# A hybrid RG-LRU and mLSTM block on 8 cores: normalized heads transposed by DMA instead of TensorE, with the order around them changed

## Chip, cores and metric

One Trainium2 chip, 8 cores, each with two of the 16 sequences (4096 tokens of 1024 channels). The cores share nothing but the weights that they read. The metric is the device time of the slowest core in microseconds, the median of the runs.

## What is computed

A decoder block on float32 input x of (16, 2048, 1024). The core of the reference:

```python
xn = rms_norm(x, g_pre); proj = xn @ w_in          # r_x r_z m_x m_z m_o m_i m_f gate_r gate_m
u   = causal_dwconv(r_x);  h_r = rg_lru(u, headwise(u, w_a) + b_a, headwise(u, w_x) + b_x, lam)
y_r = h_r * silu(r_z)
c = silu(causal_dwconv(m_x)); q, k = headwise(c, w_q), headwise(c, w_k) / 16; v = headwise(m_x, w_v)
h_m = sigmoid(m_o) * mlstm_chunkwise(q, k, v, i_pre, logf)     # 4 heads of 256, chunks of 128
h_m = (h_m - mu) * rsqrt(var + EPS) * ml_norm_g + ml_skip * c  # normalized per token and head
y_m = h_m * silu(m_z)
y = sigmoid(gate_r) * (y_r @ w_branch_r) + sigmoid(gate_m) * (y_m @ w_branch_m)
return x + rms_norm(y @ w_out, g_post)
```

In mlstm_chunkwise each chunk gives numerators (its own scores times values, plus query times the state carried in) and then an update of the state with an outer product of keys and values.

## The kernel before

Each core goes through 8 tiles of 512 tokens (T, t = 0 to 7), and in each tile through 4 phases (h = 0 to 3), one for each mLSTM head of 256 channels and the 256 RG-LRU channels of the same number: P = 4t + h, 32 phases. In a phase the 512 tokens fall into 4 chunks (sub). Activations lie with channels on the partitions, except where the mLSTM needs tokens on the partitions: output gates, numerators and their normalization (`to_`, `hn`).

Every engine has its own instruction list, written out by hand in one function for each engine with the same helpers, and every dependence is a semaphore. TensorE writes into 6 PSUM banks in rotation (`fill`, L312, NROT = 6) and waits until the bank's last reader has emptied it; banks 6 and 7 (BDC) take the state products. The merge of tile t-1 (gates `gr`, `gm`, branch products `br`, `bm`, 32 items) is dealt out over the 11 gaps of phases h = 0 to 2 of tile t (L261, `gap(P, g)`), and its 8 output products `("o", t-1, sub, half)` over gaps of phase h = 3 (GAPS_OUT, L31). Each engine works on an item at the same gap.

What the change touches, in the order of a phase P:

- TensorE (L551 on): `values` (L394), `queries` (L404, waits for the bf16 copy `cbf` of the convolved input), `keys` (L415: 8 transposes of `cbf` into a bank, which ScalarE copies to `cb`, L775), gap 0, `heads_back(P-1)` (L423: 8 transposes of the normalized heads `hn` of the phase before, 128x128 each, into a bank), `rg_gates` (L431), gap 1, `step_a(P, 0)` (L452: scores, then the state's outer product into banks 6 and 7), `out_gates(P, 0)` (L441), gap 2, `step_b(P, 0)` (L471: masked scores times values, L479, and queries times state, L483), gap 3, `step_a(P, 1)`, `out_gates(P, 1)`, gap 4, `step_b(P, 1)`, and so on; at the end the convolution of the next phase (`m_conv`, L383), the second half of m_z, and gap 10. In h = 0 and 1 the rows of the next x tile are transposed after gaps 6 and 10 (`x_rows`, L338).
- ScalarE (L836 on): `heads_scale(P-1)` (L748: writes `hn`, 4 activations), `values` (L755), `queries` (L768), `keys` (L775), `state_read(P, 0)` (L787: state to bf16), gap 0, `rg_tanh` (L697), gap 1, `rg_tanh`, `out_gates(P, 0)` (L781), gap 2, `rg_decay` (L719), `state_read(P, 1)`. In an output item it squares the bank into a scrap tile `sqj` with a row sum (L816).
- VectorE (L1167 on): gap 0, `heads_out(P-1)` (L1097: 2 fused multiply-adds from the transposed bank into `c32`, L1103, and 2 products into `ymT`, L1113, the input of `bm`), gap 1, `rg_input(P, 0)` (L1002), `step_a(P, 0)` (L1041: scores times mask to `smT`), `state(P, 0)` (L1049), `rg_input(P, 1)`, gap 2, `step_b(P, 0)` (L1066), gap 3, `step_a(P, 1)`, `state(P, 1)`, and so on; at the end `heads_norm` (L1078), gap 9, `heads_shift` (L1091, bias for `heads_scale`), gap 10, `r_conv(P+1, 1)` (L993, 3 fused multiply-adds), and the last output sums or `x_turn` (L930, empties the bank of `x_rows`). In h = 3 it also prepares the decays of the next tile (`gate_peaks`, L960, `gate_shift`, L965).
- GpSimd (L1431 on): near the end `heads_root(P)` (L1368), gap 9 (for an output item three small operations, L1387 to L1392), `c_cast` (L1349: writes `cbf`), `u_cast` (L1343), gap 10, then `c_skip` (L1355) of the next phase.
- SyncE (L1482 on) issues the transfers in order: weight blocks of 256 KB into two rings of 8 slots (`feed_h` for projections, `feed_g` for the merge), input rows, residual rows and output rows. A feed waits until TensorE has used the slot's last block.

The one line with which `hn` becomes a transposed bank:

```python
i = E.do(e.transpose(bank_bf(b)[:, e2 * 512 + sub * 128:e2 * 512 + (sub + 1) * 128], hn[:, sub, e2 * 128:(e2 + 1) * 128], ident[:]))
```

## Time and profile before

| | |
|---|---|
| time of 3 runs | 1538.21, 1539.37, 1541.38 us; median 1539.37 |
| the profiled execution | 1538.17 us, of which the span of the slowest core is 1536.4 us |
| spans of the 8 cores | 1530.2 to 1536.4 us |
| busy | TensorE 93%, VectorE 65%, ScalarE 66%, GpSimd 27% |
| DMA queues, share of the 16 engines' span | SyncE's queue 47.6%, GpSimd's 10.8% |

How to read it: a busy share is the union of an engine's instructions over the span. The profile's length of a TensorE instruction runs from its start to its last result; the next one starts long before that, so a group's cost on the engine is the distance from its start to the start of the next group. The last column of a timeline row, in brackets, is the idle time ahead of the instruction and what ended it.

### The profile page before, as it was taken

To read this page: it belongs to the slowest core of one execution; us is meant where nothing else is said; L and a number is where in the kernel's file an instruction comes from. 1 tells how busy PE (TensorE), PEld (TensorE's weight loads), DVE (VectorE), ACT (ScalarE), POOL (GpSimd) and SP (SyncE) were. 2 spreads that over 40 slices of the span, in tenths; PEclk is the share of its full clock that TensorE was granted. 3 is DMA by queue.
4 is the path that set the end of the run, shared out by engine and by line. 5 is a ranking of instruction groups with operands and counts; after the bars stand their busy time and mean duration, and the time that the engine had idled before them with its cause. 6 is when DMAs were issued, how large, how long until landed. Compare 5 with 4: busy or idle time off the path is not lost.

```text
span 1536.4 us, 24786 instructions; the slowest of 8 cores (1530.2 to 1536.4 us)
## 1 busy us (share of the span) xinstructions
PE 1434.8 (93%) x8192; PEld 761.4 (50%) x8192; DVE 997.8 (65%) x1851; ACT 1019.1 (66%) x1687; POOL 412.0 (27%) x765
## 2 busy tenths in 40 slices
PE   4878899999999999999999999999999999999897
PEld 2444455554555555555555445555455555555443
DVE  2665866577665876667766686658766576666623
ACT  4776777676677767767776667767677776656512
POOL 4532333323212222212322221222322123222112
PEclk9898999999999999999999999999999999999999
DMA  9976699875744365452853537444664436445374
...
DMA packets 119502, 243.60 MB, mean 159 GB/s; under 512 B 13264, under 2 KB 13776, under 8 KB 119376
## 3 DMA queue, kind: packets, MB, share of 16 engines
q1 hardware_dynamic: 106608, 218.87, 47.6%
q0 software_dynamic: 12768, 23.15, 10.8%
...
## 4 chain that ended last, share of the span: by engine, by line
PE 71%; DVE 10%; ACT 8%; POOL 5%; issue 4%; DMA 2%; DVEq 0%; POOLq 0%; SPq 0%; ACTq 0%
PE ps L335 22%; PE ps L490 13%; PE ps L504 13%; PE ps L449 6%; PE ps L514 4%; DVE s_u L1000 3%; PE ps L391 2%; PE ps L468 1%; POOL s_cbf L1353 1%; PE ps L483 1%; POOL s_rs L1373 1%; ACT s_sqj L816 1%; PE ps L412 1%; PE ps L356 1%; ACT s_hn L753 1%
## 5 line engine op out<-in xcount | busy, mean ns | idle before, releaser
L335 PE MATMUL ps<-s_xnT,s_ringH 128*128 128x512 bf16 x2048 | 473.2, 379 | 1.3 <-DVE s_to_ L1071 1.3
L335 PEld LDWEIGHTS ps<-s_xnT,s_ringH 128*128 128x128 bf16 x2048 | 198.1, 98 | 221.2 <-DVE s_to_ L1071 3.9
L490 PE MATMUL ps<-s_xnT,s_ringG 128*128 128x512 bf16 x1024 | 243.3, 381 | 12.1 <-DVE s_xnT L936 10.0
L1381 POOL TENSOR_TENSOR s_yT<-s_ty 128x512 bf16<-128x512 f32 x64 | 83.8, 1309 | 339.7 <-DVE s_ty L1125 339.7
L808 ACT ACTIVATE s_trm<-ps 128x512 f32<-128x512 f32 x128 | 76.7, 599 | 134.5 <-PE ps L490 134.5
L490 PEld LDWEIGHTS ps<-s_xnT,s_ringG 128*128 128x128 bf16 x1024 | 98.8, 98 | 120.8 <-DVE s_xnT L936 11.0
L1000 DVE SCALAR_TENSOR_TENSOR s_u<-s_rxf,s_pv,s_u 128x512 f32<-128x512 f32 x192 | 147.8, 770 | 4.5
L1347 POOL CAST s_ubf<-s_u 128x512 bf16<-128x512 f32 x64 | 39.4, 616 | 347.4 <-DVE s_u L1000 347.4
L740 ACT ACTIVATE s_szm<-ps 128x512 f32<-128x512 f32 x64 | 38.2, 597 | 137.2 <-PE ps L335 137.2
L449 PE MATMUL ps<-s_ringH,s_xnT 128*128 128x256 bf16 x1024 | 125.5, 277 | 0.0
L514 PE MATMUL ps<-s_ringG,s_yT 128*128 128x512 bf16 x512 | 118.9, 382 | 4.1 <-DVE s_ty L1144 2.6
L504 PE MATMUL ps<-s_ymT,s_ringG 128*128 128x512 bf16 x512 | 121.1, 379 | 0.2 <-DVE s_ymT L1113 0.2
L504 PE MATMUL ps<-s_yrT,s_ringG 128*128 128x512 bf16 x512 | 121.3, 380 | 0.0
L449 PEld LDWEIGHTS ps<-s_ringH,s_xnT 128*128 128x128 bf16 x1024 | 101.1, 99 | 14.1 <-issue 0.3
L1064 DVE SCALAR_TENSOR_TENSOR s_Cst<-s_Cst,s_gcol,ps 128x514 f32<-128x514 f32 x112 | 83.2, 743 | 25.1 <-ACT s_Cbf L796 24.7
L1125 DVE SCALAR_TENSOR_TENSOR s_ty<-s_trm,ps 128x512 f32<-128x512 f32 x64 | 44.0, 687 | 84.8 <-PE ps L504 84.7
L1123 DVE SCALAR_TENSOR_TENSOR s_ty<-s_trm,ps 128x512 f32<-128x512 f32 x64 | 44.0, 687 | 82.7 <-PE ps L504 75.6
L796 ACT ACTIVATE s_Cbf<-s_Cst,s_gcol 128x514 bf16<-128x514 f32 x120 | 87.1, 726 | 1.7 <-DVE s_Cst L1059 1.4
L735 ACT ACTIVATE ps<-ps 128x512 f32<-128x512 f32 x64 | 37.3, 582 | 73.2 <-PE ps L335 72.9
L1071 DVE SCALAR_TENSOR_TENSOR s_to_<-s_to_,ps 128x257 f32<-128x257 f32 x128 | 53.5, 418 | 49.6 <-PE ps L483 43.3
L514 PEld LDWEIGHTS ps<-s_ringG,s_yT 128*128 128x128 bf16 x512 | 49.8, 98 | 59.2 <-DVE s_ty L1144 3.0
L504 PEld LDWEIGHTS ps<-s_ymT,s_ringG 128*128 128x128 bf16 x512 | 49.8, 98 | 56.5 <-DVE s_ymT L1113 0.8
...
## 6 DMA issues: line engine op xcount, KB each, us to landing
s_ringH<-wbf SPq DMA_DIRECT2D x280, 256.0 KB, 2.8
s_ringG<-wbf SPq DMA_DIRECT2D x280, 256.0 KB, 2.8
...
s_ringH<-wbig POOLq DMA_DIRECT2D x40, 256.0 KB, 6.3
wbf<-s_ringH SPq DMA_DIRECT2D x40, 256.0 KB, 5.9
s_ringG<-wbig POOLq DMA_DIRECT2D x40, 256.0 KB, 8.9
wbf<-s_ringG SPq DMA_DIRECT2D x40, 256.0 KB, 8.5
```

The lines of the kernel that those rows point to most:

```text
L335: i = E.do(e.matmul(bank(b), ringH[:, s, k, :], xnT[:, tb, k, :], start=k == 0, stop=k == KC - 1))
L449: i = E.do(e.matmul(bank(b)[:, s2 * 256:(s2 + 1) * 256].rearrange("p (a c) -> p a c", a=2), xnT[:, tb, k, t0:t0 + 128], ringH[:, s:s + 2, ...
L490: i = E.do(e.matmul(bank(b), ringG[:, s, k, :], xnT[:, it[1] % 3, k, :], start=k == 0, stop=k == KC - 1))
L504: i = E.do(e.matmul(bank(b), ringG[:, s, k, :], y[:, t % 2, k, :], start=k == 0, stop=k == KC - 1))
L514: i = E.do(e.matmul(bank(b).rearrange("p (a c) -> p a c", a=4), yT[:, k, sub * 128:(sub + 1) * 128], ringG[:, s - 3:s + 1, k, :], start=k ...
L796: E.do(e.activation(Cbf[:, sub % 2, :, 0:257], Cst[:, h, :, 0:257], AF.Copy, scale=gcol[:, t % 2, 32 + sub * 4 + h:33 + sub * 4 + h])).the ...
L808: E.do(e.activation(trm[:, g, :], bank(b), AF.Tanh, scale=0.5)).then_inc(emptied[b], 1)
L1000: E.do(e.scalar_tensor_tensor(u32[:, p2, :], rxf[:, p2, jj:jj + T], pv[:, PV_RCW + jj, c:c + 1], u32[:, p2, :], ALU.mult, ALU.add)).then_i ...
L1064: E.do(e.scalar_tensor_tensor(Cst[:, h, :, 0:257], Cst[:, h, :, 0:257], gcol[:, t % 2, 32 + sub * 4 + h:33 + sub * 4 + h], dc, ALU.mult, A ...
L1071: E.do(e.scalar_tensor_tensor(to_[:, sub, 0:257], to_[:, sub, 0:257], 1.0, bank(b)[:, 128:385], ALU.add, ALU.mult)).then_inc(emptied[b], 1)
L1123: E.do(e.scalar_tensor_tensor(t1m, trm[:, 0, :], 1.0, bank(b), ALU.add, ALU.mult)).then_inc(emptied[b], 1)
L1381: E.do(e.tensor_tensor(yT[:, j, :], t1m, y2, ALU.add)).then_inc(sem("y_up"), 1)
```

## The change

The normalized heads of phases 8 to 30 are transposed by a DMA that SyncE issues, from `hn` into a new SBUF tile `hT`, in place of 8 TensorE transposes. ScalarE's `heads_scale` of these phases moves behind `state_read(P, 0)`, VectorE's `heads_out` behind `step_b(P, 0)` and the state update, and `r_conv(P+1, 1)` ahead of `heads_shift` and gap 10. The first state product of a phase (from phase 4 on) moves behind its first numerators on TensorE and VectorE; `outer` is the second half of the old `step_a` and directly follows `step_a` for chunks 1 to 3. The last output item moves from gap 9 to gap 10 on every engine. The merge items go in the order gr0 br0 gm0, then gr(j+1) bm(j) br(j+1) gm(j+1), at last bm7. Key transposes stay on TensorE with the bank's columns laid out another way. The scrap tile `sqj` goes (its 1 KB per partition makes room for `hT`), and some residual and input rows are loaded one or two gaps earlier. The diff, cut to its core (unchanged lines between are marked by "..."):

```diff
@@ -23,13 +23,23 @@
 LAG = 4
+TURN = 8
...
 GAPS_MERGE = [(0, g) for g in range(11)] + [(1, g) for g in range(11)] + [(2, g) for g in range(11) if g != 4]
-GAPS_OUT = (2, 3, 5, 6, 7, 8, 9, 9)
+GAPS_OUT = (2, 3, 5, 6, 7, 8, 9, 10)
...
+
+def merge_order(t):
+
+    order = [("gr", t, 0), ("br", t, 0), ("gm", t, 0)]
+    for j in range(7):
+        order += [("gr", t, j + 1), ("bm", t, j), ("br", t, j + 1), ("gm", t, j + 1)]
+    return order + [("bm", t, 7)]
@@ -190,11 +199,12 @@
     qT = sb("qT", [128, 2, T], BF16)
-    cb = sb("cb", [128, NSUB, 256], BF16)
+    cb = sb("cb", [128, 2, NSUB, 128], BF16)
...
     hn = sb("hn", [128, NSUB, 256], BF16)
+    hT = sb("hT", [128, NSUB, 2, 128], BF16)
@@ -248,8 +258,7 @@
     for t in range(NT):
-        for j in range(8):
-            g_uses += [(k, t, j) for k in ("gr", "br", "gm", "bm")]
+        g_uses += merge_order(t)
@@ -258,7 +267,7 @@
     for t in range(1, NT):
-        for (dh, g), it in zip(GAPS_MERGE, [(k, t - 1, j) for j in range(8) for k in ("gr", "br", "gm", "bm")]):
+        for (dh, g), it in zip(GAPS_MERGE, merge_order(t - 1)):
@@ -273,6 +282,9 @@
+
+    def heads_by_dma(P):
+        return TURN <= P < NP - 1
@@ -417,10 +429,12 @@
                 for kc in range(2):
-                    i = E.do(e.transpose(bank_bf(b)[:, sub * 256 + kc * 128:sub * 256 + (kc + 1) * 128], cbf[:, kc, sub * 128:(sub + 1) * 128], ident[:]))
+                    i = E.do(e.transpose(bank_bf(b)[:, kc * 512 + sub * 128:kc * 512 + (sub + 1) * 128], cbf[:, kc, sub * 128:(sub + 1) * 128], ident[:]))
...
         def heads_back(P):
+            if heads_by_dma(P):
+                return
@@ -458,14 +472,17 @@
+
+        def outer(P, sub):
             if not closes(P, sub):
-                for key in (("ct", P), ("v", P, sub // 2)):
-                    vb, vn = table.of[key]
-                    E.wait_ge(emptied[vb], vn)
+                vb, vn = table.of[("v", P, sub // 2)]
+                E.wait_ge(emptied[vb], vn)
+                vb, vn = table.of[("ct", P)]
+                E.wait_ge(emptied[vb], vn)
...
                 for kc in range(2):
-                    i = E.do(e.matmul(ps[:, BDC + kc, 0:257], cb[:, sub, kc * 128:(kc + 1) * 128], wva[:, sub, 0:257], start=True, stop=True))
+                    i = E.do(e.matmul(ps[:, BDC + kc, 0:257], cb[:, kc, sub, :], wva[:, sub, 0:257], start=True, stop=True))
@@ -573,11 +590,17 @@
                 step_a(P, 0)
+            if P < 4:
+                outer(P, 0)
+            if P > 0:
...
             step_b(P, 0)
+            if P >= 4:
+                outer(P, 0)
...
             step_a(P, 1)
+            outer(P, 1)
@@ -618,11 +643,10 @@
             x_next(P, 10)
-        for j in range(8):
-            for k in ("gr", "br", "gm", "bm"):
-                if j == 0 and k == "br":
-                    heads_back(NP - 1)
-                item((k, NT - 1, j))
+        for i, it in enumerate(merge_order(NT - 1)):
+            if i == 1:
+                heads_back(NP - 1)
+            item(it)
@@ -748,7 +772,10 @@
             if P > 0:
-                look(E, ("ht", P - 1))
+                if heads_by_dma(P - 1):
+                    E.wait_ge(sem("h_turned"), 16 * (P - TURN))
+                else:
+                    look(E, ("ht", P - 1))
@@ -812,8 +839,10 @@
                 E.wait_ge(sem("o_sq"), 2 * i + hf)
+                if sub == 0 and hf == 0 and t + 2 < NT:
+                    look(E, ("x", t + 2, NSUB - 1))
                 E.flush()
-                e.activation(sqj[:], bank(b), AF.Square, accum_out=ss2[:, sub % 2, hf:hf + 1]).then_inc(sem("o_sq"), 1)
+                e.activation(xs[:, 0:T], bank(b), AF.Square, accum_out=ss2[:, sub % 2, hf:hf + 1]).then_inc(sem("o_sq"), 1)
@@ -838,13 +867,16 @@
             if P > 0:
-                heads_scale(P - 1)
+                if not heads_by_dma(P - 1):
+                    heads_scale(P - 1)
...
             state_read(P, 0)
+            if heads_by_dma(P - 1):
+                heads_scale(P - 1)
@@ -897,12 +929,10 @@
             gap(P, 10)
-        item(("gr", NT - 1, 0))
-        heads_scale(NP - 1)
-        for j in range(8):
-            if j > 0:
-                item(("gr", NT - 1, j))
-            item(("gm", NT - 1, j))
+        for i, it in enumerate(merge_order(NT - 1)):
+            if i == 1:
+                heads_scale(NP - 1)
+            item(it)
@@ -1096,17 +1126,27 @@
             t, h = P // 4, P % 4
-            b = look(E, ("ht", P))
+            if heads_by_dma(P):
+                E.wait_ge(sem("h_turned"), 16 * (P - TURN + 1))
+            else:
+                b = look(E, ("ht", P))
...
                 E.wait_ge(sem("scm_up"), 2 * P + e2 + 1)
-                i = E.do(e.scalar_tensor_tensor(c32[:, P % 2, e2, :], bank_bf(b)[:, e2 * 512:(e2 + 1) * 512], pv[:, PV_MNG, c:c + 1], c32[:, P % 2, e2, :], ALU.mult, ALU.add))
-                i.then_inc(emptied[b] if e2 == 1 else sem("m_t1"), 1)
+                if heads_by_dma(P):
+                    c4 = c32[:, P % 2, e2, :].rearrange("p (s c) -> p s c", s=NSUB)
+                    i = E.do(e.scalar_tensor_tensor(c4, hT[:, :, e2, :], pv[:, PV_MNG, c:c + 1], c4, ALU.mult, ALU.add))
+                    i.then_inc(sem("h_read") if e2 == 1 else sem("m_t1"), 1)
+                else:
+                    i = E.do(e.scalar_tensor_tensor(c32[:, P % 2, e2, :], bank_bf(b)[:, e2 * 512:(e2 + 1) * 512], pv[:, PV_MNG, c:c + 1], c32[:, P % 2, e2, :], ALU.mult, ALU.add))
+                    i.then_inc(emptied[b] if e2 == 1 else sem("m_t1"), 1)
...
                 after(E, ("mz", P, e2))
-                if e2 == 1:
+                if e2 == 1 and heads_by_dma(P):
+                    E.wait_ge(sem("h_read"), P - TURN + 1)
+                elif e2 == 1:
@@ -1128,7 +1168,7 @@
-        def out_scale(t, sub):
+        def out_scale(t, sub, halves=(0, 1)):
@@ -1138,7 +1178,7 @@
                 E.wait_ge(sem("o_sum"), i - 1)
-            for hf in range(2):
+            for hf in halves:
@@ -1179,12 +1219,17 @@
             step_a(P, 0)
-            state(P, 0)
+            if P < 4:
+                state(P, 0)
...
             step_b(P, 0)
+            if P >= 4:
+                state(P, 0)
+            if heads_by_dma(P - 1):
+                heads_out(P - 1)
@@ -1237,22 +1282,23 @@
             if outs:
-                out_scale(t - 1, 3)
+                out_scale(t - 1, 3, (0,))
+            if Q < NP and heads_by_dma(P):
+                r_conv(Q, 1)
...
             gap(P, 10)
-            if Q < NP:
+            if Q < NP and not heads_by_dma(P):
...
             if outs:
+                out_scale(t - 1, 3, (1,))
...
                 x_turn(t + 1, 2 * h + 1)
-        item(("br", NT - 1, 0))
-        heads_out(NP - 1)
-        for j in range(8):
-            if j > 0:
-                item(("br", NT - 1, j))
-            item(("bm", NT - 1, j))
+        for i, it in enumerate(merge_order(NT - 1)):
+            if i == 2:
+                heads_out(NP - 1)
+            item(it)
@@ -1536,6 +1582,12 @@
+        def heads_turn(P):
+            E.wait_ge(sem("hn_up"), 4 * P + 4)
+            if P > TURN:
+                E.wait_ge(sem("h_read"), P - TURN)
+            E.do(e.dma_start_transpose(out=hT[:].rearrange("p s e c -> p (s e) c"), in_=hn[:].rearrange("p s c -> p (s c)"))).then_inc(sem("h_turned"), 16)
@@ -1565,6 +1617,8 @@
             gap(P, 1)
+            if heads_by_dma(P - 1):
+                heads_turn(P - 1)
@@ -1595,17 +1651,16 @@
             gap(P, 9)
+            if h == 2 and t > 0:
+                rows_in(("r", t - 1, 3))
+            if h == 3:
+                rows_in(("x", t + 2, 0))
...
                 rows_in(("x", t + 1, 3))
-            if h == 2 and t > 0:
-                rows_in(("r", t - 1, 2))
-                rows_in(("r", t - 1, 3))
-            if h == 3:
-                rows_in(("x", t + 2, 0))
```

Not shown: the same reordering of `outer` for chunks 2 and 3, `if P > 0` around VectorE's call of `heads_out(P - 1)` with `and not heads_by_dma(P - 1)`, the key copy's new axis names, and `rows_in(("r", t - 1, 2))`, now behind gap 8 of h = 2.

## Rows read from the trace of the kernel before

**Rows 1.** The page, part 1: busy time of each engine.

```profile
PE 1434.8 (93%) x8192; PEld 761.4 (50%) x8192; DVE 997.8 (65%) x1851; ACT 1019.1 (66%) x1687; POOL 412.0 (27%) x765
```

**Rows 2.** Timeline of TensorE, start of phase 16 (h = 0): start, us, operation, idle before.

```profile
740.21 1.02 PE L412 MATMUL ps<-s_cbf,s_wM 128*128 128x512 bf16 x4 [1.87 <-POOL s_cbf L1353]
...
741.51 1.89 PE L490 MATMUL ps<-s_xnT,s_ringG 128*128 128x512 bf16 x8
743.24 0.61 PE L428 MATMUL ps<-s_ident,s_hn 128*128 128x128 bf16 x8
743.69 0.38 PE L437 MATMUL ps<-s_ubf,s_wa 128*128 128x512 bf16 x1
```

**Rows 3.** Timeline of GpSimd, end of phase 15 (h = 3).

```profile
734.52 1.01 POOL L1373 TENSOR_TENSOR s_rs<-s_epsv,s_neghalf 128x4 f32<-128x4 f32 x1 [0.87 <-DVE s_epsv L1090]
...
736.66 1.00 POOL L1392 TENSOR_TENSOR s_rs<-s_ms,s_neghalf 128x1 f32<-128x1 f32 x1
737.61 2.45 POOL L1353 CAST s_cbf<-s_c 128x512 bf16<-128x512 f32 x2
```

**Rows 4.** Timelines of TensorE, VectorE and GpSimd around the start of phase 14 (h = 2).

```profile
652.03 1.90 PE L490 MATMUL ps<-s_xnT,s_ringG 128*128 128x512 bf16 x8 [1.66 <-DVE s_xnT L936]
...
648.52 2.32 DVE L1000 SCALAR_TENSOR_TENSOR s_u<-s_rxf,s_pv,s_u 128x512 f32<-128x512 f32 x3
650.76 1.22 DVE L936 TENSOR_TENSOR s_xnT<-ps,s_pv 128x1024 bf16<-128x1024 bf16 x1
...
644.57 1.18 POOL L1353 CAST s_cbf<-s_c 128x512 bf16<-128x512 f32 x2
```

**Rows 5.** Timeline of TensorE, phase 15 (h = 3), to its second numerators.

```profile
694.14 1.04 PE L401 MATMUL ps<-s_wv,s_mxb 128*128 128x256 bf16 x8
...
697.37 0.39 PE L439 MATMUL ps<-s_ubf,s_wx 128*128 128x512 bf16 x1 [0.22 <-ACT s_wva L764]
698.16 0.38 PE L437 MATMUL ps<-s_ubf,s_wa 128*128 128x512 bf16 x1 [0.40 <-POOL s_ubf L1347]
...
699.26 0.28 PE L459 MATMUL ps<-s_qT,s_cbf 128*128 128x128 bf16 x2 [0.51 <-ACT s_cb L779]
...
703.10 0.27 PE L479 MATMUL ps<-s_wva,s_smT 128*128 128x257 bf16 x1
...
707.66 0.40 PE L483 MATMUL ps<-s_Cbf,s_qT 128*128 128x257 bf16 x2 [0.15 <-ACT s_Cbf L796]
```

**Rows 6.** Timeline of ScalarE, start of phase 15 (h = 3).

```profile
693.80 2.07 ACT L753 ACTIVATE s_hn<-s_to_,s_nmr,s_rs 128x256 bf16<-128x256 f32 x4 [0.58 <-DVE s_nmr L1095]
695.78 1.54 ACT L764 ACTIVATE s_wva<-ps,s_gcol 128x256 bf16<-128x256 f32 x4
...
699.06 0.76 ACT L796 ACTIVATE s_Cbf<-s_Cst,s_gcol 128x514 bf16<-128x514 f32 x1
699.68 0.71 ACT L713 ACTIVATE s_tr<-ps,s_hba 128x512 f32<-128x512 f32 x1
...
701.96 0.66 ACT L785 ACTIVATE s_to_<-ps 128x512 f32<-128x512 f32 x1
```

**Rows 7.** Timeline of VectorE, start of phase 15 (h = 3).

```profile
697.26 1.40 DVE L1103 SCALAR_TENSOR_TENSOR s_c<-ps,s_pv,s_c 128x512 f32<-128x512 bf16 x2
698.58 1.81 DVE L1113 TENSOR_TENSOR s_ymT<-s_c,s_szm 128x512 bf16<-128x512 f32 x2
701.15 0.92 DVE L1006 SCALAR_TENSOR_TENSOR s_u<-s_ti,s_u 128x512 f32<-128x512 f32 x1 [0.76 <-ACT s_ti L717]
...
703.45 1.27 DVE L963 TENSOR_TENSOR_SCAN s_gl<-s_gA,s_Gext 4x512 f32<-4x512 f32 x1
...
705.70 0.26 DVE L1047 TENSOR_TENSOR s_smT<-ps,s_maskT 128x128 bf16<-128x128 f32 x1
```

**Rows 8.** The page, part 6, two transfers of 256 KB: median us to landing last.

```profile
s_ringH<-wbf SPq DMA_DIRECT2D x280, 256.0 KB, 2.8
...
wbf<-s_ringG SPq DMA_DIRECT2D x40, 256.0 KB, 8.5
```

9 lines of the change are left out of this document (6 added, 3 removed).

## The prediction, written before the changed kernel ran

> **What bounds the kernel now.** I read the busy shares first: TensorE has 1434.8 us of work in a span of 1536.4 us, no other engine is over two thirds [rows 1]. So time can come from three places only: TensorE work that goes, TensorE idle time that goes, and idle time that is made. Next I read TensorE's timeline from end to end and kept the rows with an idle time in brackets. From 200 us on, a tile has the same stalls every time, and all but the output's 0.5 us stand near the change. Two go at once by their place: 1.87 us ahead of the queries of h = 0, waiting for GpSimd's `cbf` [rows 2], six times (phases 8, 12, to 28); and 1.66 us ahead of gap 0 of h = 2, waiting for VectorE's `x_turn` [rows 4], five times in the phases that the DMA serves (10 to 26). The third is a group at the start of h = 3, 0.22 + 0.40 + 0.51 = 1.13 us [rows 5]. Last I read ScalarE and VectorE in h = 3, where they are densest [rows 6, 7]: which of them is late next decides what the change is worth.
>
> **Transposes off TensorE.** The profile gives 8 transposes 0.61 us, but that is first start to last result; the next group starts 0.45 us after them (743.24 to 743.69) [rows 2]. That is what 23 phases (8 to 30, used in 9 to 31) each give back, say 0.44 us: 10.1 us if nothing else is late. The bank that they filled goes too, so the rotation is one step looser in these phases.
>
> The Trainium skill ("VectorE: DVE Perf Modes", The three transpose paths) gives a 128x128 bf16 transpose 390 ns on TensorE. By that, 8 would give back 3.1 us a phase and 23 phases 72 us. The trace disagrees, 0.45 us for 8, since they follow each other in the array; the sum goes by the row.
>
> **Last output item to gap 10.** The cast waits in GpSimd's order behind `heads_root` (734.52, 1.01 us) and the three small operations of the last output item, which end at 737.66; `cbf` is done at 740.06 [rows 3]. With the item behind, the two casts start at about 735.5 and end by 738.0 even at 2.45 us. On TensorE the item's 1.73 us (the pitch of 8 full matmuls, 741.51 to 743.24 [rows 2]) come between the convolution and the queries, so the queries are due at 738.3, not earlier than now without the stall. All 1.87 us go: 6 x 1.87 = 11.2 us. VectorE's second half of that output waits for its square until 738.1 and then has only two sums ahead of the first merge product: hidden.
>
> **`r_conv` ahead of gap 10.** Now VectorE waits for the gap's matmuls, then does 2.24 us of `r_conv`, then `x_turn` until 651.98 [rows 4]. Moved, `r_conv` fills the wait, `x_turn` ends near 649.8, and gap 0 can start at 650.4: 5 x 1.66 = 8.3 us. It now runs beside GpSimd's casts, 1.18 us from 644.57 [rows 4]; were they to take 2.45 us as they do there [rows 3], `cbf` would be there at 647.0, and the queries are due at about 649.0 (650.37, the end of TensorE's work ahead of its wait, less 8 transposes and 4 matmuls). `heads_shift` is later by 2.2 us, which the later `heads_scale` covers.
>
> **`heads_scale` behind the keys, `heads_out` behind the state.** ScalarE's chain in h = 3 is now `heads_scale` 1.98 us from 693.80, then 3.90 us to 699.68 for values, queries, keys and state, then four tanh to 701.96 [rows 6]. After, the values can start only when their matmuls (694.14 [rows 5]) are through, at about 694.75; 3.9 us to 698.65, `heads_scale` to 700.65, the first tanh pair to 701.8, the second to 702.95, the gate to 703.5. So the three small stalls go, but TensorE, which could be at the first numerators at 703.10 - 1.13 - 0.44 = 701.5, waits for a mask product behind `rg_input` (0.84 us from 701.15 [rows 7]): 701.8 + 0.84 + 0.26 = 702.9. Then VectorE's list: second `rg_input` to 703.6, `gate_peaks` and `step_b` 2.25 (703.45 to 705.70, of which the scan 1.2), state 0.66: 706.5. `heads_out` took 1.32 + 1.81 = 3.1 us beside GpSimd's `c_skip` [rows 7]; away from it I take 2.9 us. The second mask product is there at 706.5 + 2.9 + 0.26 = 709.7, where TensorE now starts the state's half at 707.66 [rows 5]. **A loss of 2.1 us** in the five h = 3 phases 11 to 27 and, without `gate_peaks`, 0.8 us in phase 31: 11.3 us, the 0.44 us already in it. Work that stood in VectorE's idle stretch now stands in its dense one.
>
> In the other 17 phases the same lists, counted from the phase's first matmul: `hn` done at 6.7 us, first numerators at 10.1 us, second at 16.2 us (pitch 1.73). For h = 2, where gaps 2 and 3 both hold a VectorE product of 0.65 us: 10.8 + 0.65 + 1.05 + 0.66 + 2.9 + 0.65 + 0.26 = 16.9, so 0.7 us late, 6 x 0.7 = 4.2 us. In h = 0 and 1 it is 0.3 to 0.8 us early: nothing, and TensorE keeps 17 x 0.44 = 7.5 us.
>
> **The DMA itself.** No row shows a transposing transfer. Nearest rows of 256 KB on SyncE's queue: 2.8 us for weights into SBUF, 8.5 us for the slowest kind [rows 8]; below 2.8 us nothing would be gained, as nobody asks yet. What is hidden: `hn` is done at 6.7 us, VectorE asks at 12 to 13 us; in h = 3 700.65 against 706.5. Slack about 6 us everywhere. I take 4 us, nearer the weights (same bytes, same queue, few other transfers then): free. SyncE waits for `hn` at this place, with rows out, `feed_g` of gaps 2 and 3 and `feed_h` behind it; it would have waited for gap 1's matmuls until about 6 us anyway (in h = 3 from the start, where no merge feed is due), and the rings hold 8 blocks: nothing.
>
> **The rest.** `outer` behind `step_b`: 2 matmuls moved; it frees `step_a` from waiting for `cb` (0.51 us, counted). The merge order puts bm0 in gap 4, where its last product of `heads_out` is 0.5 us early; br(j+1) follows bm(j) by one gap and waits for one GpSimd add of 1.3 us, with more than 1.73 us between. Tail and first two tiles: as now.
>
> **Sum** against the profiled execution's own 1538.2 us (span 1536.4 and 1.8 around it): -11.2 - 8.3 - 7.5 + 11.3 + 4.2 = -11.5, 1526.7 us. The median of the runs stands 1.2 us above that execution: **1528 us**.
>
> **Rivals.**
> - *Nothing new is late.* VectorE has a third of its time free [rows 1] and may keep up if its waits shift too; then all stalls and 23 x 0.44 go: 10.1 + 11.2 + 8.3 + 6.5 = 36 us, 1503. Against: both lists of h = 3 are full. 0.12.
> - *The transfer is late, slower than before.* Between `hn` and `heads_out` there are 6 us; from there each further microsecond holds VectorE, its mask product and TensorE's second numerators, 23 times. At 8.5 us: 2.5 x 23 = 57 us more, 1585. For it: transposing writes pieces much smaller than a weight block's rows. 0.24. The same page gives a 128x128 block 1309 ns by DMA; eight in sequence would be an estimated 10.5 us and 1631 us. Against that, the skill ("Advanced Engine Details and Errata", X-Bar Transpose (TRN2)) has such transfers as fast as regular ones, which would be the 2.8 us row and my sum. No row decides between them.
> - *It gives back what it gains.* The two big stalls stay in part: `cbf` late because the casts run beside `r_conv` or `x_turn` behind a stall of `heads_out`, and h = 3 loses 3 us. Half of 19.5 us gone and 5 us more lost: about 1542. 0.12.
> - The forecast has 0.52, its own range 1515 (no loss in h = 3) to 1537 (`heads_out` 0.2 us longer in 23 phases, `cbf` 0.7 us late in 6).
>
> **How the numbers follow.** Within 0.2% (3.1 us, about what a measurement of this kernel can tell from no change) is 1536 to 1542. Faster: 0.49 of the forecast's, 0.12 and a little of the third rival: 0.64. Same 0.10. Slower 0.26. The range runs from the full gain to the late transfer at 8.5 us, 1503 to 1585, and leaves out a slower transfer.
>
> **What would show it.** TensorE's timeline: no `hn` transposes in phases 9 to 31; no wait for `cbf` at the start of h = 0, none for `x_turn` in h = 2; in h = 3 a wait of about 2 us for `smT` ahead of the second numerators and one of about 1.5 us ahead of the first, and 0.7 us in h = 2. The transfer lands 3 to 6 us after issue, and VectorE's `heads_out` is not waiting for it. If VectorE idles ahead of `heads_out` with the DMA named, the late rival holds; if `smT` keeps nobody waiting, the first does.

## The result, and the profile after

Slower. Median 1558.32 us over 5 runs against 1539.37 us over 5 runs of the kernel before; ratio 1.0122, 95% interval 1.0110 to 1.0134. That is 18.8 us more by the ratio, where 11.5 us less was forecast. Here and below a ratio leaves out the executions in which the cores of one die show a lower granted clock and need longer.

From the page of the changed kernel: span, busy times, and the landing time of a weight block; then the busy times of core 1 in the same execution:

```profile
span 1554.1 us, 24285 instructions; the slowest of 8 cores (1546.5 to 1554.1 us)
...
PE 1423.4 (92%) x7865; PEld 749.7 (48%) x8008; DVE 1000.5 (64%) x1851; ACT 1018.4 (66%) x1687; POOL 416.7 (27%) x765
...
s_ringH<-wbf SPq DMA_DIRECT2D x280, 256.0 KB, 3.0
```

```profile
PE 1430.8 (92%) x8008; PEld 748.3 (48%) x8008; DVE 1000.8 (65%) x1851; ACT 1017.6 (66%) x1687; POOL 415.3 (27%) x765
```

The span is 17.7 us longer than before. The count of matmuls on the slowest core fell by 327 [rows 1], though only 184 were taken away: 143 records are missing from its trace, and its 1423.4 us of busy time are too few by them. Core 1, where none is missing, is busy for 1430.8 us, 4.0 us less than before [rows 1] and not 10.1. So work is read here from the starts of groups, and not from counts or busy times.

All instructions that touch `hT`: the issue on SyncE (min, median, max in ns), what VectorE idled for it in all (us, times), and the time to landing:

```profile
L1589 SPq DMA_TRANSPOSE s_hT<-s_hn x23: 1231/1232/3857, 430.3 to 1439.7; - x23
...
  DMA s_hT<-s_hn: 6.8, 4
...
DMA to landing us min/median/max: 3.0/3.6/8.9
```

3.6 us in the median, where 4 us was taken. But in four of the five phases with h = 0 that the DMA serves (12, 16, 20, 24) the transfer landed 7.1 to 8.9 us after its issue, and VectorE's `heads_out` waited for it: these are the four waits, 0.9 to 2.7 us each, 6.8 us in all. TensorE's timeline at the start of phase 24 (h = 0), the counterpart of [rows 2]:

```profile
1113.62 1.03 PE L424 MATMUL ps<-s_cbf,s_wM 128*128 128x512 bf16 x4
...
1116.83 1.89 PE L507 MATMUL ps<-s_xnT,s_ringG 128*128 128x512 bf16 x8 [1.73 <-DMA s_ringG<-wbf]
...
1131.23 0.39 PE L521 MATMUL ps<-s_ymT,s_ringG 128*128 128x512 bf16 x1 [0.21 <-DVE s_ymT L1153]
```

The wait for `cbf` is gone, as forecast. In its place the first merge gate waits 1.73 us for its own weight block, and bm0's last matmuls wait for `ymT` (in phase 24 only 0.21 us, in phase 16 it was 1.31 us). Phase 25 (h = 1), from the second pair of recurrence gates to the second scores and state product, first in the kernel before, then in the changed one:

```profile
1154.27 0.38 PE L439 MATMUL ps<-s_ubf,s_wx 128*128 128x512 bf16 x1
1154.49 0.28 PE L459 MATMUL ps<-s_qT,s_cbf 128*128 128x128 bf16 x2
...
1160.35 0.28 PE L459 MATMUL ps<-s_qT,s_cbf 128*128 128x128 bf16 x2
1160.46 0.38 PE L468 MATMUL ps<-s_wva,s_cb 128*128 128x257 bf16 x2
```

```profile
1166.20 0.38 PE L453 MATMUL ps<-s_ubf,s_wx 128*128 128x512 bf16 x1
1167.11 0.28 PE L473 MATMUL ps<-s_qT,s_cbf 128*128 128x128 bf16 x2 [0.54 <-ACT s_trm L835]
1167.69 1.92 PE L463 MATMUL ps<-s_ringH,s_xnT 128*128 128x256 bf16 x16 [0.29 <-ACT s_tr L737]
...
1173.45 0.28 PE L473 MATMUL ps<-s_qT,s_cbf 128*128 128x128 bf16 x2
1174.02 0.39 PE L485 MATMUL ps<-s_wva,s_cb 128*128 128x257 bf16 x2 [0.29 <-DVE s_Cst L1094]
```

ScalarE in the same stretch (the key copy, `heads_scale`, the merge gate's tanh, the first recurrence tanh):

```profile
1162.95 1.06 ACT L806 ACTIVATE s_cb<-ps 128x1024 bf16<-128x1024 bf16 x1
...
1164.47 2.10 ACT L780 ACTIVATE s_hn<-s_to_,s_nmr,s_rs 128x256 bf16<-128x256 f32 x4
1166.43 0.62 ACT L835 ACTIVATE s_trm<-ps 128x512 f32<-128x512 f32 x1
1166.91 0.73 ACT L737 ACTIVATE s_tr<-ps,s_hba 128x512 f32<-128x512 f32 x1
```

The scores L473 go into the bank that the merge gate used, and wait until ScalarE has read it: the tanh at 1166.43 stands behind `heads_scale`. In brackets is 0.54 us, but the distance from L453 (1166.20) to L473 (1167.11) is 0.91 us where 0.21 us is the pitch: this stall cost its bracket and 0.16 us more. The out gates wait for the next tanh (0.58 instead of 0.11 us), and the state product L485 waits for the first state update, which now stands behind `step_b` on VectorE (0.57 instead of 0.11 us). Phase 23 (h = 3), TensorE and then VectorE, counterparts of [rows 5] and [rows 7]:

```profile
1071.63 1.92 PE L463 MATMUL ps<-s_ringH,s_xnT 128*128 128x256 bf16 x16 [0.56 <-ACT s_cb L806]
1074.85 1.89 PE L531 MATMUL ps<-s_ringG,s_yT 128*128 128x512 bf16 x8 [1.30 <-ACT s_tr L737]
...
1080.29 0.39 PE L485 MATMUL ps<-s_wva,s_cb 128*128 128x257 bf16 x2 [1.16 <-DVE s_Cst L1094]
...
1083.02 0.28 PE L496 MATMUL ps<-s_wva,s_smT 128*128 128x257 bf16 x1 [0.59 <-DVE s_smT L1077]
```

```profile
1075.46 0.69 DVE L1036 SCALAR_TENSOR_TENSOR s_u<-s_ti,s_u 128x512 f32<-128x512 f32 x1 [6.37 <-ACT s_ti L741]
...
1078.42 0.39 DVE L1101 SCALAR_TENSOR_TENSOR s_to_<-s_to_,ps 128x257 f32<-128x257 f32 x1
...
1079.48 0.75 DVE L1094 SCALAR_TENSOR_TENSOR s_Cst<-s_Cst,s_gcol,ps 128x514 f32<-128x514 f32 x1
1080.15 1.41 DVE L1138 SCALAR_TENSOR_TENSOR s_c<-s_hT,s_pv,s_c 128x512 f32<-128x512 bf16 x2
1081.47 1.29 DVE L1153 TENSOR_TENSOR s_ymT<-s_c,s_szm 128x512 bf16<-128x512 f32 x2
1082.67 0.28 DVE L1077 TENSOR_TENSOR s_smT<-ps,s_maskT 128x128 bf16<-128x128 f32 x1
```

VectorE's list runs without a gap from `rg_input` at 1076.62 through scan, `step_b` 1078.42, state update 1079.48, `heads_out` 1080.15 to 1082.67, and only then comes the mask product that TensorE's second numerators (1083.02) wait for. That is the order of the forecast, within half a microsecond of its times counted from the phase's start. TensorE's waits are not the forecast's: 0.59 us for `smT` ahead of the second numerators, where about 2 us was expected, since TensorE had by then stood 1.16 us for the state update, and none for `smT` ahead of the first, since it had stood 0.56 us and 1.30 us for ScalarE.

The lengths of the four phases of tile 5 (phases 20 to 23), each from the start of its first value matmuls to that of the next phase's, in the profiled execution of each kernel. The experiments are described below:

| kernel | h=0 | h=1 | h=2 | h=3 |
|---|---|---|---|---|
| before | 47.1 | 45.1 | 46.3 | 43.4 |
| changed | 46.4 | 46.3 | 46.4 | 45.3 |
| p1, last output item only | 45.8 | 45.1 | 46.3 | 43.3 |
| p4, merge order only | 47.1 | 45.2 | 47.1 | 43.4 |
| p5, state order only | 47.4 | 45.6 | 46.5 | 43.2 |
| p6, DMA group only | 52.6 | 45.1 | 44.9 | 44.9 |
| u2, changed without DMA | 46.3 | 45.8 | 47.4 | 43.2 |
| a2, changed, DMA not for h = 3 | 46.3 | 46.3 | 46.4 | 43.3 |
| p3, no DMA, two moves kept | 45.8 | 45.1 | 44.4 | 43.4 |
| v1, p3 with DMA, early | 53.8 | 45.1 | 44.0 | 45.1 |
| v3, p3 with DMA in h = 1, 2 | 46.8 | 45.1 | 44.0 | 43.4 |

In tiles 2 to 6 the phases h = 1 to 3 are within 0.9 us of these, but for v1's h = 3, which is 45.1 us in tiles 4 and 5 and 43.2 to 43.4 us in the others. h = 0 differs by up to 1.3 us, with the landing of weight blocks, and is 50.4 us once (a2, tile 3, where the transfer landed after 9.8 us). The long h = 0 of v1 and p6 stands in tiles 3 to 6 and not in tile 2 (45.8 and 47.9 us): phase 8 takes the heads of phase 7, which TensorE still transposes.

### The profile page after: what moved, and what is told of

Its sections match the earlier page's. It is cut to its first block, busy times and chain, and to the rows that moved or that the text cites. A ratio compares the mean times of both kernels' runs of the same rounds, so it can differ in the third digit from the quotient of the medians.

```text
span 1554.1 us, 24285 instructions; the slowest of 8 cores (1546.5 to 1554.1 us)
## 1 busy us (share of the span) xinstructions
PE 1423.4 (92%) x7865; PEld 749.7 (48%) x8008; DVE 1000.5 (64%) x1851; ACT 1018.4 (66%) x1687; POOL 416.7 (27%) x765
## 2 busy tenths in 40 slices
DMA packets 143789, 249.62 MB, mean 161 GB/s; under 512 B 37552, under 2 KB 38064, under 8 KB 143664
## 3 DMA queue, kind: packets, MB, share of 16 engines
q1 hardware_dynamic: 130896, 224.90, 47.9%
## 4 chain that ended last, share of the span: by engine, by line
PE 62%; DVE 14%; ACT 9%; issue 7%; DMA 5%; POOL 3%; SPq 1%; DVEq 0%; POOLq 0%; ACTq 0%; another core or an unknown queue 0%
PE ps L347 20%; PE ps L507 11%; PE ps L521 10%; PE ps L463 5%; PE ps L531 4%; DMA s_ringG<-wbf 3%; PE ps L403 2%; DMA s_hT<-s_hn 2%; ACT s_hn L780 2%; DVE s_Cst L1094 1%; DVE s_ti L1047 1%; PE ps L424 1%; DVE s_u L1030 1%; PE ps L485 1%; PE ps L413 1%
## 5 line engine op out<-in xcount | busy, mean ns | idle before, releaser
L347 PE MATMUL ps<-s_xnT,s_ringH 128*128 128x512 bf16 x1999 | 467.4, 380 | 7.7 <-DVE s_to_ L1101 5.1
L507 PE MATMUL ps<-s_xnT,s_ringG 128*128 128x512 bf16 x992 | 234.8, 379 | 7.3 <-DMA s_ringG<-wbf 4.2
L1030 DVE SCALAR_TENSOR_TENSOR s_u<-s_rxf,s_pv,s_u 128x512 f32<-128x512 f32 x192 | 159.8, 833 | 4.5
L521 PE MATMUL ps<-s_ymT,s_ringG 128*128 128x512 bf16 x492 | 117.9, 379 | 4.4 <-DVE s_ymT L1153 2.5
L1036 DVE SCALAR_TENSOR_TENSOR s_u<-s_ti,s_u 128x512 f32<-128x512 f32 x64 | 45.6, 713 | 103.1 <-ACT s_ti L741 102.8
L1165 DVE SCALAR_TENSOR_TENSOR s_ty<-s_trm,ps 128x512 f32<-128x512 f32 x64 | 43.9, 686 | 78.2 <-PE ps L521 74.1
```

Source lines behind the costliest of these rows:

```text
L347: i = E.do(e.matmul(bank(b), ringH[:, s, k, :], xnT[:, tb, k, :], start=k == 0, stop=k == KC - 1))
L507: i = E.do(e.matmul(bank(b), ringG[:, s, k, :], xnT[:, it[1] % 3, k, :], start=k == 0, stop=k == KC - 1))
L521: i = E.do(e.matmul(bank(b), ringG[:, s, k, :], y[:, t % 2, k, :], start=k == 0, stop=k == KC - 1))
L1030: E.do(e.scalar_tensor_tensor(u32[:, p2, :], rxf[:, p2, jj:jj + T], pv[:, PV_RCW + jj, c:c + 1], u32[:, p2, :], ALU.mult, ALU.add)).then_i ...
L1036: E.do(e.scalar_tensor_tensor(u32[:, p2, :], ti[:, p2, :], 1.0, u32[:, p2, :], ALU.add, ALU.mult)).then_inc(sem("rg_u2"), 1)
```

## The experiments

Ratios are to the kernel before on the same chip, with the 95% interval. Three theories stood after the first reading: A, the state order (one pair of banks for the state products); B, the bank rotation, one bank shorter without the heads' bank; C, the transfer itself and what it delays. Two came with later runs: D, the merge order, and E, the places on ScalarE and VectorE that go with the DMA.

**Undone in the changed kernel: the state order (u1_outer_first)**

```diff
-            if P < 4:
-                outer(P, 0)
+            outer(P, 0)
...
             step_b(P, 0)
-            if P >= 4:
-                outer(P, 0)
```

and the same for `state` on VectorE.

> The changed kernel with one part undone: the first state product and its state update stand ahead of the first numerators again in phases 4 to 31, as before the change. Theory A (the single pair of state banks: the second state product now waits for the first state update, which stands behind step_b on VectorE): in the changed kernel's trace this wait moves the next group by 0.46 us in h = 0 to 2 and by 1.33 us in h = 3, so 22 x 0.46 + 6 x 1.33 = 18 us at most come back, about 1542 us, ratio 1.002. Theory B (the rotation of six banks, one bank shorter without the heads' transposes, makes scores and gates wait for ScalarE's late tanh): the state order is hidden behind these waits, so under 4 us come back, ratio 1.010 or more. Theory C (the transposing DMA and what it delays): no change, 1.012.

1549.22 us, ratio 1.0069 (1.0047 to 1.0091). 0.0053 or 8.2 us come back, half of A's upper bound: A holds as a part, and C is not the whole.

**Undone: the DMA (u2_no_dma)**

```diff
-TURN = 8
+TURN = 32
```

> The changed kernel with the DMA switched off for all phases (heads transposed on TensorE, ScalarE's, VectorE's and the r_conv places as before), everything else of the change kept. Theories B and C, by which the loss hangs on what goes with the DMA: it goes, and with 12 us from the last output item at gap 10 it is about 1530 to 1534 us, ratio 0.995. Theory A: the state order stays in and costs its 0.46 us and 1.33 us in 28 phases (18 us), so about 1545 us, ratio 1.004.

1548.34 us, ratio 1.0058 (1.0040 to 1.0076). It came out 3 us above A's 1545 and far from the other expectation: without any DMA the changed kernel is still slower than before. 0.0064 or 10 us hang on the DMA group. The trace shows 5.1 us of waits for the first gate's weights in h = 0 and a new one at the end of h = 2, followed in p4.

**Undone: the bank rotation (u3_skip_bank)**

```diff
             if heads_by_dma(P):
+                rot[0] += 1
                 return
```

> The changed kernel, but the rotation of PSUM banks skips one bank where the heads' transposes stood, so that every later group has the bank that it had before. Nothing else moves. Theory B: the wait of the first scores for the merge gate's tanh (0.70 us by the distance of the groups, 17 phases) goes, and 0.2 us in h = 3, where the mask product is the next to be late; the gates' wait of 0.46 us for the first recurrence tanh stays: 9 to 13 us back, ratio 1.004 to 1.006. Theories A and C: under 2 us, ratio 1.011 or more.

1558.96 us, ratio 1.0135 (1.0119 to 1.0151). B falls. TensorE in phase 25 of this run:

```profile
1168.74 0.38 PE L452 MATMUL ps<-s_ubf,s_wa 128*128 128x512 bf16 x1
1169.85 0.39 PE L454 MATMUL ps<-s_ubf,s_wx 128*128 128x512 bf16 x1 [0.74 <-ACT s_trm L836]
1170.08 0.28 PE L474 MATMUL ps<-s_qT,s_cbf 128*128 128x128 bf16 x2
```

The scores no longer wait for the merge gate's tanh, but the recurrence gate L454 ahead of them now does, for 0.74 us. The time is no better, so which group stands in the bank does not matter; in either case TensorE waits for the late tanh.

**One part alone on the kernel before: the last output item (p1_gap10)**

```diff
-GAPS_OUT = (2, 3, 5, 6, 7, 8, 9, 9)
+GAPS_OUT = (2, 3, 5, 6, 7, 8, 9, 10)
...
-                out_scale(t - 1, 3)
+                out_scale(t - 1, 3, (0,))
...
+                out_scale(t - 1, 3, (1,))
```

> The kernel before with one part of the change alone: the last output item at gap 10, with the second half of VectorE's scaling there. If the step of the prediction holds (the wait for the convolved input's copy at the start of h = 0 goes, 1.87 us shown and 2.03 us by the distance of the groups, 6 times): 12 us less, 1527 us, ratio 0.992. Rival: the weights of the next merge, fed four at a time by the same item, come later, and the first gate waits for its block, as it does in the changed kernel (4.2 us over 6 tiles): 1531 us, ratio 0.995.

1533.76 us, ratio 0.9963 (0.9951 to 0.9976): 5.7 us less, half of the step. Who TensorE waited for, in all, times and longest:

```profile
PE ps L490 <- DMA s_ringG<-wbf: 6.7, 6, 1.9
```

The rival held in kind; its 0.995 lies just under the interval. The `cbf` wait of h = 0 is gone, and six waits of 1.1 us in the mean for the gate's weight block stand in its place. In the kernel before that block landed 1.8 to 2.9 us after the start of phases 12 to 28, where TensorE without its stall would have asked for it at 2.2 us: in four of these five phases it was late already, hidden behind the first wait. In p1 it landed at 2.6 to 4.1 us, though by the phase's start it was issued later only once; why was not tested.

**Alone: the merge order (p4_merge_order)**

```diff
-        for j in range(8):
-            g_uses += [(k, t, j) for k in ("gr", "br", "gm", "bm")]
+        g_uses += merge_order(t)
```

and the same order in the gaps and in the tail of each engine.

> The kernel before with the merge items in the new order alone. Theory D (the order costs by itself: bm6 now stands in gap 7 of h = 2 and gives VectorE 0.65 us more ahead of step_b(3), whose bank the last m_z half needs; the trace of the changed kernel without DMA still shows that wait, 3.9 us in six phases): 4 to 6 us slower, 1544 us, ratio 1.003. Rival: the order changes nothing by itself and that wait comes from the state order: within 1 us of 1539, ratio 1.000.

1546.28 us, ratio 1.0035 (1.0022 to 1.0048): 5.4 us more. Theory D holds. Its wait for the last m_z half's bank (in the kernel before it was 1.3 us for two times in all):

```profile
PE ps L343 <- DVE s_to_ L1076: 5.5, 8, 1.1
```

bm6 went from gap 6 to gap 7 of h = 2, where VectorE has the next chunk and the convolution ahead of `step_b(3)`.

**Alone: the state order (p5_state_order)**

> The kernel before with the first state product and its update behind the first numerators alone (phases 4 to 31). Theory A (one pair of state banks): the second state product waits for the first update, 0.46 us by the distance of groups in h = 0 to 2 and more in h = 3: 9 to 13 us slower, ratio 1.006 to 1.009. Rival: undone in the changed kernel it gave back 9 us only because VectorE was already late there; alone on the kernel before VectorE has the time and it costs under 4 us, ratio 1.000 to 1.002.

The diff is the part `outer`/`state` of the change and nothing else. 1547.33 us, ratio 1.0036 (1.0018 to 1.0054): 5.5 us more, between the two expectations. The wait for the state banks in this run, bracket times:

```profile
PE ps L470 <- DVE s_Cst L1074: 4.2, 11, 0.5
```

**Alone: the DMA group (p6_dma_alone)**

The changed kernel with `merge_order` returning the old order, the old state order and the last output item at gap 9.

> The changed kernel with merge order, state order and the last output item's gap as before: only the DMA and what goes with it (late heads_scale, late heads_out, early r_conv) is left. The prediction's sum for these parts was 8.3 + 7.5 - 15.5 us = nothing, 1539 us. Theory E (its ScalarE and VectorE placement costs more than the transposes give back: scores, gates and first output in h = 3 wait for tanh, the second numerators for the mask product): 1542 to 1548 us, ratio 1.002 to 1.006. Rival: with the state order gone the DMA pays its 10 us of transposes and the 8.3 us of x_turn: 1525 us, ratio 0.99.

1566.90 us, ratio 1.0172 (1.0151 to 1.0193): slower than the whole change, beyond both expectations.

```profile
PE ps L518 <- DVE s_ymT L1147: 21.7, 8, 5.6
...
PE ps L493 <- DVE s_smT L1071: 15.6, 11, 2.8
```

With the old order bm0 stands in gap 3, and the late `heads_out` holds it for 21.7 us in 8 waits. So the merge order, which costs 5 us by itself, may be there to hide this; the changed kernel with the old order alone was not run.

But its late place is only a part of that. TensorE in phase 20, VectorE ahead of it, and TensorE in phase 28:

```profile
949.87 0.39 PE L518 MATMUL ps<-s_ymT,s_ringG 128*128 128x512 bf16 x1 [4.58 <-DVE s_ymT L1147]
```

```profile
947.80 1.41 DVE L1132 SCALAR_TENSOR_TENSOR s_c<-s_hT,s_pv,s_c 128x512 f32<-128x512 bf16 x2 [2.46 <-DMA s_hT<-s_hn]
```

```profile
1322.69 0.39 PE L518 MATMUL ps<-s_ymT,s_ringG 128*128 128x512 bf16 x1 [2.06 <-DVE s_ymT L1147]
```

In phases 12, 16, 20 and 24 the transfer landed 7.1 to 9.2 us after its issue, `heads_out` waited 1.7 to 3.5 us for it, and h = 0 is 52.6 to 54.0 us long. In phase 28 it landed in 5.3 us, VectorE did not wait, TensorE's wait is 2.06 us, and h = 0 is 1.4 us longer than in the kernel before (47.4 against 46.0 us). h = 1 is as long as in the kernel before (45.1 us).

**ScalarE's place, in p6 (p7_dma_scale_early) and in the whole change (a1_after_scale_early)**

```diff
-                if not heads_by_dma(P - 1):
-                    heads_scale(P - 1)
+                heads_scale(P - 1)
...
-            if heads_by_dma(P - 1):
-                heads_scale(P - 1)
```

> As the run with the DMA group alone (1566.9 us, ratio 1.0172), but ScalarE's heads_scale stays at the start of the phase. It splits theory E. If the late tanh behind heads_scale is what costs: the waits of scores, gates and first output for ScalarE (17 us shown in that run's trace, 14 of them behind tanh or the key copy) go: 1553 us, ratio 1.008. If VectorE's late heads_out costs: the 21.5 us in h = 0 ahead of bm0's last two matmuls and the 12.4 us in h = 3 ahead of the second numerators stay, ratio 1.014 or more.

1564.54 us, ratio 1.0134 (1.0098 to 1.0170). The first expectation, 1.008, lies outside the interval and the second, 1.014 or more, at its middle and above; TensorE's waits for `ymT` stayed (21.9 us). The interval overlaps that of p6, so that the run gained anything is not shown.

> The changed kernel with ScalarE's heads_scale back at the start of the phase, all else changed (1558.3 us, ratio 1.0122). If ScalarE's lateness is the DMA group's cost in h = 1 and 2 (scores wait 0.70 us and gates 0.46 us for tanh by the distance of groups, 11 phases) these go: 12 us at most, less what the values' later start gives back, so 6 to 9 us: 1550 to 1552 us, ratio 1.007 to 1.008. If the banks' rotation is the cost and ScalarE's place is not: no change, 1.012.

1557.60 us, ratio 1.0114 (1.0092 to 1.0136): no change. h = 1 and h = 2 became 0.4 and 0.7 us shorter, h = 3 1.1 us longer, where ScalarE's work on the values now stands behind `heads_scale` and the recurrence gates wait for it (1.12 us ahead of one in phase 23). ScalarE's list at a phase's start is full: either of the two orders makes somebody wait.

**The changed kernel with the heads of h = 3 left on TensorE (a2_after_not_h3)**

```diff
-        return TURN <= P < NP - 1
+        return TURN <= P < NP - 1 and P % 4 != 2
```

(and the semaphores' counts to match)

> The changed kernel, but the heads that are used in h = 3 stay on TensorE with their work where it was, so the DMA serves 17 phases. The prediction's h = 3 term (VectorE's heads_out moved into its dense stretch) is 2.1 us a phase; the phase is 2.0 us longer with the DMA than without it (45.27 against 43.24 us between the traces with and without DMA). If that is the term: 6 x 2.0 = 12 us back, 1546 us, ratio 1.0045. If h = 3 only shows what earlier phases shift into it: under 4 us back, ratio 1.010 or more.

1548.92 us, ratio 1.0062 (1.0046 to 1.0078). 0.0060 or 9.2 us back, and h = 3 is 43.3 us long again instead of 45.3. The h = 3 term holds, in kind and in size.

**The transfers alone (u4_idle_dma)**

u2 with the 23 transfers issued and nobody reading them.

> The changed kernel with heads on TensorE everywhere (as in the run without DMA, 1548.3 us, ratio 1.0058), and the 23 transposing transfers issued all the same at their place, their result not used. It measures what the transfers cost by themselves. Theory C (they hold up SyncE's queue and the weights behind them): the first merge gate of h = 0 waits longer for its weights, 1 us and more in six tiles, ratio 1.010. Theories A, D, E (the transfers are free, the loss is in what was moved around them): ratio 1.005 to 1.007.

1545.47 us, ratio 1.0040 (1.0024 to 1.0056), not above u2's 1.0058. Their landing in this run:

```profile
DMA to landing us min/median/max: 3.1/3.7/8.3
```

Theory C falls for the queue: the transfers cost nothing by themselves, though those of h = 0 landed late here too. What a late one costs its reader is another matter, as p6 shows, and v1 and v2 below.

**Without DMA, two moves kept (p3_gap10_shift_rconv, p3_again)**

```diff
             heads_shift(P)
+            if Q < NP and P >= 4:
+                r_conv(Q, 1)
             gap(P, 10)
-            if Q < NP:
+            if Q < NP and P < 4:
                 r_conv(Q, 1)
```

on top of p1.

> No DMA: the kernel before with the last output item at gap 10 and, from phase 4 on, r_conv behind heads_shift but ahead of gap 10. If the x_turn wait at the start of h = 2 goes by the place of r_conv alone (1.66 us shown, 1.83 by distance, 6 times) and the 1.2 us group of h = 3 that waits for the copy of u goes too: 11 us less than with the output item alone (1534 us), so 1523 us, ratio 0.990. Rival: heads_shift and the copies on GpSimd run beside r_conv and get longer, so that the wait for the convolved input comes in every phase: no gain over 1534 us, ratio 0.996.

1524.45 us, ratio 0.9891 (0.9874 to 0.9907). The `x_turn` wait of h = 2 is gone (46.3 to 44.4 us), and the kernel beats both. Against p1 that is 0.0072 or 11.1 us.

> The best run's kernel again, unchanged (no DMA, last output item at gap 10, r_conv ahead of gap 10), to stand on the same chip beside the one with 12 transfers: 1524 us, ratio 0.989.

1522.43 us, ratio 0.9894 (0.9878 to 0.9909): the same again.

**p3 with the DMA, all neighbours in place (v1_dma_early), not for h = 3 (v2_dma_early_not_h3), only for h = 1 and 2 (v3_dma_early_h1_h2)**

SyncE issues at the phase's start, `heads_scale` and `heads_out` stand where they stood before the change. The three are the changed kernel with its other parts undone, so they keep its key bank layout, its scrap space and its earlier loads, which p3 has not, and leave the heads' bank out of use as in u3:

```diff
+            if heads_by_dma(P - 1):
+                heads_turn(P - 1)
             gap(P, 0)
```

> Built on the best run so far (no DMA, last output item at gap 10, early r_conv: 1524.5 us, ratio 0.9891): the DMA for phases 8 to 30 with every neighbour where it was before the change, heads_scale at the phase's start, the transfer issued at once, heads_out behind gap 0, old merge and state order, banks as before. If the transposes' 0.44 us is to be had when nothing is moved: 23 x 0.44 = 10 us less in h = 0 to 2, but in h = 3 heads_out waits for the landing (about 6 us into the phase) and its 2.7 us stand ahead of the first mask product: 1.5 to 2 us lost six times. Sum about 1526 us, ratio 0.990. Rival: heads_out holds the mask product back in all phases: ratio 1.000 or more.

1548.09 us, ratio 1.0058 (1.0028 to 1.0088).

> The same, but the heads that are used in h = 3 stay on TensorE, so the DMA serves only the phases in which VectorE has time. If that reasoning holds: 17 x 0.44 = 7.5 us less than 1524.5, 1517 us, ratio 0.984. Rival: the transfer lands too late in h = 0 as well, where the weights of the next merge are in the same queue (8.9 us in the changed kernel's slowest), and takes back 1 to 2 us six times: ratio 0.990.

1549.09 us, ratio 1.0060 (1.0039 to 1.0081). v2's rival held in kind, a transfer that lands too late in h = 0, but it takes back 6 to 9 us a phase and not 1 to 2. v1's rival came near in time only: h = 1 and 2 are not longer than in p3. Both runs are some 25 us over p3, the most of it in four phases with h = 0 (in v1 53.2 to 53.8 us in tiles 3 to 6, where p3 has 45.5 to 45.8). SyncE in v1 around the start of phase 24, then VectorE behind it, and the landing times of all transfers of that run:

```profile
1106.72 2.19 SPq L1550 DMA_DIRECT2D s_ringG<-wbf  x4
...
1111.11 3.19 SPq L1550 DMA_DIRECT2D s_ringG<-wbf  x4
1114.39 4.12 SPq L1576 DMA_TRANSPOSE s_hT<-s_hn  x1
1118.57 0.58 SPq L1550 DMA_DIRECT2D s_ringG<-wbf  x1
```

```profile
1123.02 1.42 DVE L1130 SCALAR_TENSOR_TENSOR s_c<-s_hT,s_pv,s_c 128x512 f32<-128x512 bf16 x2 [6.07 <-DMA s_hT<-s_hn]
```

```profile
DMA to landing us min/median/max: 3.0/3.3/10.0
```

The transfer was issued at 1114.39 behind the eight `ringG` blocks that the last output products had freed, its issue took 4.12 us instead of 1.23, and VectorE idled 6.07 us ahead of `heads_out` for it. TensorE behind it, and the stretch's windows (length, busy time of TensorE and its loads, VectorE, ScalarE, GpSimd, then granted clock, DMA share, GB/s):

```profile
1127.10 0.40 PE L494 MATMUL ps<-s_wva,s_smT 128*128 128x257 bf16 x1 [4.51 <-DVE s_smT L1069]
...
1127.71 3.62 PE L519 MATMUL ps<-s_ymT,s_ringG 128*128 128x512 bf16 x8
1131.13 0.42 PE L471 MATMUL ps<-s_qT,s_cbf 128*128 128x128 bf16 x2
...
1131.77 2.37 PE L461 MATMUL ps<-s_ringH,s_xnT 128*128 128x256 bf16 x16
1134.19 1.67 PE L505 MATMUL ps<-s_xnT,s_ringG 128*128 128x512 bf16 x7
```

```profile
1117.00:1124.00 7.00, 5.58 (x36) 3.08 (x34) 0.98 (x2) 5.58 (x10) 0.51 (x1) 1.00 1.12 309
1124.00:1131.00 7.00, 3.90 (x11) 1.65 (x12) 5.24 (x11) 4.84 (x8) 0.30 (x2) 0.63 0.64 252
```

In the first window the DMA engines are full (share 1.12 at 309 GB/s). TensorE stands still for 4.51 us shown, and the granted clock of the next window is 0.63, so part of it ran at 1.2 instead of 2.4 GHz: the 8 full matmuls from 1127.71 take 3.42 us until 1131.13, where 1.73 us is the pitch, and the 16 of L461 after them 2.42 us (1131.77 to 1134.19) instead of 1.73. The stall of 4.51 us cost 4.5 + 0.2 + 1.7 + 0.7 = 7.1 us.

> Built on the best run (1524.5 us, ratio 0.9891): the DMA only for heads used in h = 1 and h = 2, 12 phases from 9 to 30, issued at once, neighbours where they were. In the run with all phases h = 2 was 0.45 us shorter and h = 1 not at all, since the first recurrence gate's bank there is emptied at the same moment with or without the transposes, and h = 0 lost 7 us behind the burst of weight blocks. So 6 x 0.45 = 2.7 us less than the best run, ratio 0.987 to 0.988. If the loss of the earlier run was not the burst in h = 0 but the transfer at large: ratio above 0.991.

1517.76 us, ratio 0.9871 (0.9842 to 0.9901). Landing times:

```profile
DMA to landing us min/median/max: 3.0/3.3/4.4
```

With h = 0 left out nothing lands later than 4.4 us, and the 25 us are gone: it was the burst. h = 2 is 0.4 us shorter, h = 1 not at all: there TensorE reaches the group behind the gates at the same time with and without transposes. The reason was expected (a bank that ScalarE empties) but not tried alone. The fastest median of all; its interval overlaps p3's, so it is not shown that it beats p3, only that it beats both kernels.

## Why the prediction was wrong

The sum, step by step, in us. The measured values are differences of ratios times 1539.4:

| step | predicted | measured | from |
|---|---|---|---|
| last output item | -11.2 | -5.7 | p1 |
| merge order | 0 | +5.4 | p4 |
| state order | 0 | +5.5, +8.2 | p5 alone; undone in u1 |
| DMA group, h = 0 to 2 | -8.3 - 7.5 + 4.2 = -11.6 | +0.6 | a2 less u2 |
| DMA group, h = 3 | +11.3 | +9.2 | changed less a2 |
| sum | -11.5 | +15 to +18 | whole: +18.8 |

Each measured entry carries 2 to 4 us of its interval, and the parts do not add up strictly, as p6 shows. The first three entries sum to 5.2 us with p5, while u2, which has them all and also the key bank's layout, the scrap space and the earlier loads, is 8.9 us slower than the kernel before. Those last moves were not run alone: whether the 3.7 us between are theirs stays open.

- **Two parts priced at nothing failed.** "`outer` behind `step_b`: 2 matmuls moved" counted TensorE's side only. The state banks are a single pair; the second state product waits until VectorE has made the first update, and VectorE's update had moved behind `step_b` as well. "The merge order": I followed bm0 and the adds, not the item that the reordering pushes into gap 7 of h = 2, where the mz bank had no slack.
- **The last output item**: the mechanism was right (the `cbf` wait went), the size was not. The step named no next late resource; it was the weight block of the very next group, six times 1.1 us by the brackets.
- **The DMA group in h = 0 to 2**: the terms had their mechanism (the `x_turn` wait went, the transposes went; the early `r_conv` alone, p3 against p1, even gave 11.1 us where 8.3 was in the sum), but the sum left out ScalarE as TensorE's releaser. I worked out ScalarE's late tanh for h = 3 alone and used it only for VectorE's mask product. "The rotation is one step looser" was the wrong way round: one fill less per phase brings every bank round sooner. u3 shows that this alone is not the cost: the late tanh makes TensorE wait, whichever group stands behind it. The late `heads_scale` is worth 0.4 us in h = 1 and 0.7 us in h = 2 by a1, which also shows that the phase's start is no better place for it over all. It is not all of the term: a1's h = 1 is 45.9 us, and u2, with the transposes and all neighbours in place, has 45.8 us. What else keeps the 0.44 us of the transposes from being gained there was not separated. In h = 0 it was the late transfer, next.
- **h = 3** held in size: 2.1 us a phase forecast, 2.0 measured in tile 5 between u2 and the changed kernel. VectorE's list was the forecast's; of TensorE's waits in it, the one for the state update (1.16 us) was not in the forecast, and the one for `smT` was smaller for it.
- **The transfer** held outside h = 0: 3.6 us in the median and nobody waiting. In h = 0 its "few other transfers then" failed. There eight weight blocks issued together were still landing: in the kernel before the last of them landed 8.5 to 9.4 us after the start of phases 12 to 28, which the median of 2.8 us [rows 8] hides. The slack of 6 us did not cover 7.1 to 8.9 us; in the changed kernel this cost VectorE 6.8 us and TensorE 2.5 us of waits for `ymT`. The late rival's reason, small pieces, is not what made it late: packets under 512 B rose from 13264 to 37552 by the pages of the two profiles, 1056 more for each transfer, and outside h = 0 it was fast all the same. The Trainium skill, "Advanced Engine Details and Errata" (X-Bar Transpose (TRN2)), has transposing transfers as fast as regular ones. The trace agrees roughly: 3.6 us against 3.0 us for a weight block of the same bytes. The prediction's estimate from the 1309 ns a block of the Trainium skill's "VectorE: DVE Perf Modes" (The three transpose paths), eight in sequence, was 10.5 us. The trace does not bear it out: outside h = 0 no transfer of the changed kernel took more than 5.5 us.
- **The third rival**, gains and losses near each other, was the nearest, at 1542 us and with 0.12; the chance of slower, 0.26, rested almost all on a transfer late in 23 phases, and it was late in four. The direction was wrong. That the range to 1585 holds the result is luck: its upper end stood for that other mechanism.
